# Squares of the first two tiles summed by VectorE, gate factor on ScalarE, paired residuals in a two-layer hybrid trunk

### What does this kernel compute?

```python
def rmsnorm(x, g):
    xf = x.astype(jnp.float32)
    y = xf * lax.rsqrt(jnp.mean(xf * xf, axis=-1, keepdims=True) + RMS_EPS)
    return (y * g.astype(jnp.float32)).astype(x.dtype)
...
    y = merged @ w_out
    x = x + gate_m[:, None] * rmsnorm(y, g_mix_post)

    h2 = rmsnorm(x, g_ff_pre) * (1.0 + scale_f[:, None]) + shift_f[:, None]
    y2 = jnp.square(jax.nn.relu(h2 @ w_ff1)) @ w_ff2
    return x + gate_f[:, None] * rmsnorm(y2, g_ff_post)
```

### Which lines change?

For tiles 0 and 1 of the mixer's output, ScalarE squares each chunk straight from PSUM, VectorE sums the squares, and one matmul with ones takes the sum over partitions; the same is done with the squares of x that normalise the MLP's input. ScalarE evicts these tiles with the gate's factor as scale (before, VectorE took the even chunks and the factor was applied in the residual). VectorE does their residuals two chunks at a time. The tables move the side tasks: the modulation of tile 1 goes from units 34 to 38 (1.5 chunks a unit) to units 38 to 41 (2 chunks a unit). The diff, cut to its core:

```diff
-RES_AT = {("mix", 0): (11, 1), ("mix", 1): (19, 1), ("mix", 2): (47, .6), ("mix", 3): (60, .6),
+RES_AT = {("mix", 0): (11, .7), ("mix", 1): (21, 1), ("mix", 2): (47, .6), ("mix", 3): (60, .6),
           ("ff", 0): (119, .6), ("ff", 1): (133, .6), ("ff", 2): (199, 1), ("ff", 3): (207, 1)}
 SQY_AT = {("mix", 0): (0, 1), ("mix", 1): (8, 1), ("mix", 2): (30, .6), ("mix", 3): (40, .6)}
-SUMMED_Y = {("mix", 2): 46, ("mix", 3): 57}
-SQX_AT = {("f1", 0): (12, 1), ("f1", 1): (21, 1), ("f1", 2): (48, .6), ("f1", 3): (61, .6),
+SUMMED_Y = {("mix", 0): 9, ("mix", 1): 19, ("mix", 2): 46, ("mix", 3): 57}
+SQX_AT = {("f1", 0): (12, .7), ("f1", 1): (25, 1), ("f1", 2): (48, .6), ("f1", 3): (61, .6),
           ("p1", 0): (120, .6), ("p1", 1): (136, .6), ("p1", 2): (200, 1), ("p1", 3): (211, 1)}
-STAT_AT = {("f1", 0): 21, ("f1", 1): 29, ("f1", 2): 64, ("f1", 3): 80,
+STAT_AT = {("f1", 0): 26, ("f1", 1): 35, ("f1", 2): 64, ("f1", 3): 80,
            ("p1", 0): 134, ("p1", 1): 151, ("p1", 2): 209, ("p1", 3): 219}
-SUMMED_X = (("f1", 2), ("f1", 3), ("p1", 0), ("p1", 1))
-RSTD_AT = {("mix", 0): 10, ("mix", 1): 18, ("mix", 2): 47, ("mix", 3): 58,
-           ("f1", 0): 22, ("f1", 1): 30, ("f1", 2): 65, ("f1", 3): 81,
+SUMMED_X = (("f1", 0), ("f1", 1), ("f1", 2), ("f1", 3), ("p1", 0), ("p1", 1))
+RSTD_AT = {("mix", 0): 10, ("mix", 1): 20, ("mix", 2): 47, ("mix", 3): 58,
+           ("f1", 0): 27, ("f1", 1): 36, ("f1", 2): 65, ("f1", 3): 81,
            ("f4", 0): 118, ("f4", 1): 121, ("f4", 2): 198, ("f4", 3): 200,
            ("p1", 0): 135, ("p1", 1): 152, ("p1", 2): 210, ("p1", 3): 219}
-MULT_AT = {("f1", 0): (27, 2), ("f1", 1): (33, 1.5), ("f1", 2): (66, 1.25), ("f1", 3): (82, 1.25),
+MULT_AT = {("f1", 0): (28, 2), ("f1", 1): (37, 2), ("f1", 2): (66, 1.25), ("f1", 3): (82, 1.25),
            ("p1", 0): (146, 1.25), ("p1", 1): (154, 1.25), ("p1", 2): (215, 2)}
-MODU_AT = {("f1", 0): (28, 2), ("f1", 1): (34, 1.5), ("f1", 2): (67, 1.25), ("f1", 3): (83, 1.25),
+MODU_AT = {("f1", 0): (29, 2), ("f1", 1): (38, 2), ("f1", 2): (67, 1.25), ("f1", 3): (83, 1.25),
            ("p1", 0): (147, 1.25), ("p1", 1): (155, 1.25), ("p1", 2): (216, 2)}
 
 
...
-        ysq = tuple(view(M, (32 + 8 * i) * K1, 6 * K1, F32).rearrange("p (n t) -> p n t", n=3) for i in range(2))
-        ysum_bf = tuple(view(M, (38 + 8 * i) * K1, K1, BF16) for i in range(2))
+        ysq_late = tuple(view(M, (32 + 8 * i) * K1, 6 * K1, F32).rearrange("p (n t) -> p n t", n=3) for i in range(2))
+        ysum_bf = (sqy[:, 2, :], sqy[:, 2, :], view(M, 38 * K1, K1, BF16), view(M, 46 * K1, K1, BF16))
+
+        def ysq(t, n):
+
+            if t >= 2:
+                return ysq_late[t - 2][:, n, :]
+            return (relus[1] if t == 1 else xr[:, 0, :], xr[:, 1, :], relus[0])[n]
 
...
-                if what == "mix" and t >= 2:
-                    if k == KD - 1:
-                        out, full = open_bank(("st", l, what, t), b)
-                        e.wait_ge(ysum_ready.sem, ysum_ready[l, t, k])
-                        e.matmul(out[:], lhsT=ones_bf[:], rhs=ysum_bf[t - 2], start=True, stop=True).then_inc(full, 1)
+                if what == "mix":
+                    out, full = open_bank(("st", l, what, t), b)
+                    e.wait_ge(ysum_ready.sem, ysum_ready[l, t, KD - 1])
+                    e.matmul(out[:], lhsT=ones_bf[:], rhs=ysum_bf[t], start=True, stop=True).then_inc(full, 1)
                     return
                 if k == 0:
                     open_bank(("st", l, what, t), b)
-                if what == "f4" and k == 0:
+                if k == 0:
 
                     e.wait_ge(sum_ready.sem, sum_ready[l, t, KD - 2])
                     e.matmul(ps[b][:], lhsT=ones_bf[:], rhs=sum_bf[:, t % 2, :], start=True, stop=False)
                     return
-                if what == "f4":
-                    e.wait_ge(sqf_ready.sem, sqf_ready[l, t, k])
-                    e.matmul(ps[b][:], lhsT=ones_bf[:], rhs=last_sq[:, t % 2, :], start=False, stop=True).then_inc(
-                        banks.full[b], 1)
-                    return
-                e.wait_ge(sqy_ready.sem, sqy_ready[l, what, t, k])
-                n = sqy_ready.at.get((l, what, t, k), 1) - 1
-                mm = e.matmul(ps[b][:], lhsT=ones_bf[:], rhs=sqy[:, n % 3, :], start=k == 0, stop=k == KD - 1)
-                if k < KD - 1:
-                    mm.then_inc(sqy_read.sem, sqy_read.mark((l, what, t, k)))
-                else:
-                    mm.then_inc(banks.full[b], 1)
+                e.wait_ge(sqf_ready.sem, sqf_ready[l, t, k])
+                e.matmul(ps[b][:], lhsT=ones_bf[:], rhs=last_sq[:, t % 2, :], start=False, stop=True).then_inc(
+                    banks.full[b], 1)
 
             def v_unit(l, t, i, hf, pick):
 
...
-                    e.wait_ge(x_ready.sem, x_ready[nl, "mix", t, k])
+                    e.wait_ge(x_ready.sem, x_ready[nl, "mix", t, k | 1 if t < 2 else k])
...
-                if t >= 2:
-                    if k >= 3:
-                        e.wait_ge(ysum_ready.sem, ysum_ready[l, t, k - 2])
-                    e.wait_ge(*banks.released(("y", l, t, k)))
-                    e.activation(out=ysq[t - 2][:, 0 if k == 0 else 1 + k % 2, :], in_=y_of(what, t, k),
-                                 func=AF.Square).then_inc(ysq_ready.sem, ysq_ready.mark((l, t, k)))
-                    return
-                n = sqy_ready.n
-                if n >= 3:
-                    old = squared_y[n - 3]
-                    if old[3] < KD - 1:
-                        e.wait_ge(sqy_read.sem, sqy_read[old])
-                    else:
-                        e.wait_ge(*banks.filled(("st",) + old[:3]))
-                squared_y.append((l, what, t, k))
-                key = ("y", l, t, k) if what == "mix" else ("y2", l, t // 2, k, t % 2)
-                e.wait_ge(*banks.released(key))
-                e.activation(out=sqy[:, n % 3, :], in_=y_of(what, t, k), func=AF.Square).then_inc(
-                    sqy_ready.sem, sqy_ready.mark((l, what, t, k)))
+                if k >= 3:
+                    e.wait_ge(ysum_ready.sem, ysum_ready[l, t, k - 2])
+                elif t == 1 and k > 0:
+                    e.wait_ge(ysum_ready.sem, ysum_ready[l, 0, KD - 1])
+                key = ("y", l, t, k)
+                if t < 2:
+                    e.wait_ge(*banks.filled(key))
+                    src = ps[banks.at(key)][:]
+                else:
+                    e.wait_ge(*banks.released(key))
+                    src = y_of(what, t, k)
+                e.activation(out=ysq(t, 0 if k == 0 else 1 + k % 2), in_=src,
+                             func=AF.Square).then_inc(ysq_ready.sem, ysq_ready.mark((l, t, k)))
 
             summed = []
 
...
                             folded(l, c + 1)
 
             def out_unit(l, t, c):
+                if t < 2:
+                    if (t, c) == (0, 0):
+                        e.wait_ge(mod_ready.sem, mod_ready[l, 2])
+                    square_y(l, "mix", t, c)
+                    key = ("y", l, t, c)
+                    e.activation(out=y_of("mix", t, c), in_=ps[banks.at(key)][:], func=AF.Identity,
+                                 scale=der[:, l, 8 + c:9 + c]).then_inc(banks.release(key), 1)
+                    return
                 if c % 2 == 1:
                     if t >= 2 and c == 1:
                         out_place(e, l, t)
...
                 key = ("f1", l, hf, i)
                 if i == 0:
                     e.wait_ge(bias_ready.sem, bias_ready[l, 3])
+                    e.wait_ge(ysum_ready.sem, ysum_ready[l, 1, KD - 1])
                 else:
                     if i == 1:
                         e.wait_ge(*banks.filled(("st", l) + (("mix", 1), ("f4", 1))[hf]))
...
-            def residual_pair(l, t, k):
-
-                yk, xk = ysl[:, t % 2, k:k + 2, :], x_of(l, "ff", t)[:, k:k + 2, :]
+            def residual_pair(l, what, t, k):
+
+                if what == "ff":
+                    yk = ysl[:, t % 2, k:k + 2, :]
+                else:
+                    yk = y0[:, k:k + 2, :] if t == 0 else y1[k // 4][:, k % 4:k % 4 + 2, :]
+                xk = x_of(l, what, t)[:, k:k + 2, :]
                 if k == 0:
-                    e.wait_ge(rstd_ready.sem, rstd_ready[l, "f4", t])
-                    if t >= 2:
-                        e.wait_ge(x_in[t].sem, x_in[t][l, "ff"])
+                    e.wait_ge(rstd_ready.sem, rstd_ready[l, "mix" if what == "mix" else "f4", t])
+                    if what == "mix" or t >= 2:
+                        e.wait_ge(x_in[t].sem, x_in[t][l, what])
                 e.tensor_tensor(out=yk, in0=yk, in1=ry[:, t % 2, :].unsqueeze(1).broadcast_to([128, 2, TT]),
-                                op=ALU.mult).then_inc(yr_ready.sem, yr_ready.mark((l, "ff", t, k)))
-                e.wait_ge(yr_ready.sem, yr_ready[l, "ff", t, k])
+                                op=ALU.mult).then_inc(yr_ready.sem, yr_ready.mark((l, what, t, k)))
```

(34 more changed lines are left out.)

### Where does the old version spend its time?

The page is one execution under the profiler, slowest core; times in us unless marked ns, Lnnn a source line. Parts: engine busy times, 40 slices in busy tenths (PEclk is TensorE's granted clock), DMA queues, the critical chain, the costliest instruction groups (busy, mean ns, idle before and its releaser), DMA issues.

```text
span 2055.6 us, 32058 instructions; the slowest of 8 cores (2052.9 to 2055.6 us)
## 1 busy us (share of the span) xinstructions
PE 2004.8 (98%) x10030; PEld 954.5 (46%) x10030; DVE 1117.8 (54%) x1632; ACT 1110.5 (54%) x1939; POOL 243.1 (12%) x470
## 2 busy tenths in 40 slices
PE   4999999999999999999999999999999999999998
PEld 1554444444444444444455544444444444444445
DVE  2588767787587400640058887666657771133104
ACT  3789994222487711672138999722237882135412
POOL 4132330000000000000022223200000000000000
PEclk9999999999999999999999999999999999999999
DMA  9412104655355544574331301333543473349343
GB/s 193 122 32 42 22 1 84 108 96 103 103 144 123 106 80 83 108 199 83 72 93 52 54 10 22 58 72 72 91 120 87 99 164 71 73 89 234 68 81 103
DMA packets 29057, 185.93 MB, mean 90 GB/s; under 512 B 3168, under 2 KB 6496, under 8 KB 10336
## 3 DMA queue, kind: packets, MB, share of 16 engines
q0 software_dynamic: 18544, 130.20, 35.0%
q1 hardware_dynamic: 10352, 53.69, 7.7%
HBM read 282.47 MB, written 25.17 MB: 150 GB/s over the span
## 4 chain that ended last, share of the span: by engine, by line
PE 86%; DVE 5%; issue 3%; ACT 3%; DMA 2%; POOL 0%; DVEq 0%; ACTq 0%; POOLq 0%
PE ps L911 20%; PE ps L899 19%; PE ps L852 15%; PE ps L812 5%; PE ps L827 5%; PE ps L763 5%; PE ps L870 5%; PE ps L888 4%; PE ps L753 3%; DMA Y<-w_ada 2%; PE ps L731 2%; DVE Y L1530 1%; PE ps L959 1%; ACT sqx L1013 0%; DVE xr L1670 0%
## 5 line engine op out<-in xcount | busy, mean ns | idle before, releaser
L899 PE MATMUL ps<-H,ring 128*128 128x512 bf16 x2048 | 444.9, 379 | 0.3 <-ACT sqy L1325 0.3
L911 PE MATMUL ps<-M,ring 128*128 128x512 bf16 x1952 | 422.9, 379 | 0.0
L1207 ACT ACTIVATE X<-ps,bias_sb 128x512 bf16<-128x512 f32 (+3 forms) x640 | 359.5, 630 | 26.3 <-PE ps L812 22.2
L852 PE MATMUL ps<-H,ring 128*128 128x512 bf16 x1536 | 362.8, 379 | 0.7 <-DVE M L1688 0.6
L899 PEld LDWEIGHTS ps<-H,ring 128*128 128x128 bf16 x2048 | 200.2, 98 | 242.2 <-issue 1.1
L911 PEld LDWEIGHTS ps<-M,ring 128*128 128x128 bf16 x1952 | 191.0, 98 | 230.3
L1296 ACT ACTIVATE Y<-ps 128x512 f32<-128x512 f32 x192 | 114.3, 597 | 299.3 <-PE ps L852 299.2
L852 PEld LDWEIGHTS ps<-H,ring 128*128 128x128 bf16 x1536 | 149.8, 98 | 178.8 <-issue 1.6
L827 PE MATMUL ps<-X,M 128*128 128x512 bf16 (+3 forms) x640 | 220.8, 347 | 1.4 <-POOL X L2087 1.4
L1844 DVE TENSOR_TENSOR M<-bias_sb 128x512 bf16<-128x512 f32 x128 | 88.4, 691 | 208.8 <-ACT bias_sb L1325 208.6
L1985 POOL DMA_DIRECT2D ring<-w_tiles x92 | 49.0, 533 | 1163.8 <-PE ps L899 428.4
(11 more groups left out here) (182 smaller groups left out, 2205.2 us busy)
## 6 DMA issues: line engine op xcount, KB each, us to landing
ring<-w_tiles POOLq DMA_DIRECT2D x92, 1024.0 KB, 9.2
X<-w_ada POOLq DMA_DIRECT2D x20, 1024.0 KB, 10.2
xmix<-M SPq DMA_DIRECT2D x4, 2048.0 KB, 10.0
xff<-X SPq DMA_DIRECT2D x4, 2048.0 KB, 7.2
X<-xmix SPq DMA_DIRECT2D x4, 2048.0 KB, 14.8
Y<-xT POOLq DMA_DIRECT2D x4, 1024.0 KB, 26.2
X<-xT SPq DMA_DIRECT2D x2, 2048.0 KB, 12.9
M<-xT SPq DMA_DIRECT2D x2, 2048.0 KB, 10.8
```

Of the source, the lines that this page charges most:

```text
L852: mm = e.matmul(out[:], lhsT=k8(s)[:, k, b * 128:(b + 1) * 128], rhs=H[:, t, k, :], start=k == 0, stop=k == KD - 1)
L899: mm = e.matmul(out[:], lhsT=k8(s)[:, k, cc * 128:(cc + 1) * 128], rhs=H[:, hf * 2 + tl, k, :], start=k == 0, stop=k == KD - 1)
L911: mm = e.matmul(out[:], lhsT=k32(s)[:, kc, :], rhs=aT(kc, tl), start=kc == 0, stop=kc == 31)
L1207: e.activation(out=PT[:, n % 8, off:TT], in_=ps[n % 3][:, off:TT], func=AF.Exp, bias=bias_sb[:, g, h, j:j + 1], scale=0.125).then_inc(bank ...
```

### How fast was the old version?

| what | value |
|---|---|
| median of 3 runs | 2057.72 us (2057.32 to 2058.69) |
| profiled execution, its own time | 2057.22 us |
| its span, slowest core | 2055.6 us (cores 2052.9 to 2055.6) |
| granted TensorE clock, by core | 0.995 to 0.999 |
| TensorE busy | 2004.8 us, 98% |
| VectorE busy | 1117.8 us, 54% |
| ScalarE busy | 1110.5 us, 54% |
| chain that ended last | PE 86%, DVE 5%, issue 3%, ACT 3%, DMA 2% |

### Faster or slower?

| what | before | changed |
|---|---|---|
| median of 5 runs | 2057.72 us (2057.32 to 2058.69) | 2108.51 us (2082.18 to 2379.14) |
| ratio | 1 | 1.02, 95% interval 1.0161 to 1.0239 (the runs of 2107 and 2108 us are in it) |
| profiled execution, its own time | 2057.22 us | 2082.18 us |
| its span, slowest core | 2055.6 us | 2080.6 us (cores 2076.0 to 2080.6) |
| granted TensorE clock, by core | 0.995 to 0.999 | 0.988 to 0.993 |

The change made the kernel slower. In some runs of every kernel here, that of before too, two or more cores show a lower granted clock than the others and hold the whole run back, as in four of the five runs of the changed kernel (whether it has more of them than the kernel before is not shown), so from here on a time is that of runs whose cores agree: 2082.18 us here, a single run, 24.5 us or 1.2% over 2057.7.

The account below looks back on a forecast made before the run. TensorE was taken to bound the stretch where projection meets MLP: 2057.7 - 12.1 (matmuls) - 0.8 (short waits) + 13.2 (wait for tile 1's modulation) + 4 (clock) = 2062 us, range 2054 to 2067.

Parts of the forecast that it names:

- the short waits removed: TensorE's two short waits of layer 0, 0.47 and 0.33 us, come from work that moves too: at most 0.8 us gained.
- TensorE bounds the stretch, and 56 matmuls fewer save 12.1 us: Where projection meets MLP, TensorE runs almost without a break; 28 matmuls of 0.216 us fewer a layer save 6.05 us each.
- ScalarE's modulation of tile 1, moved to units 38 to 41: ScalarE's queue there takes 11.7 us against TensorE's 5.2 us, so TensorE waits about 6.6 us a layer, 13.2 us in all.
- The clock behind that wait: After TensorE's wait for tile 1's modulation the granted clock can drop to 1.2 GHz: 2 us a layer, 4 us in all.
- VectorE pays with more additions of 0.68 us, but has idle time in these units.: Where projection meets MLP, VectorE takes on the extra additions in its idle time; no cost in the sum.
- The strongest way to the other side: Modulations interleave with less delay: wait some 4 us a layer, clock stays up, 2053 us; not slower. No separate chance given.

### Why was the prediction wrong?

The main cause of the measured outcome: the change makes TensorE wait three times in each layer, twice for VectorE's last sum of the squares of x (13.9 us in both layers together) and once for ScalarE's modulation of tile 1 (13.8 us), 27.7 us in all, and the granted clock behind the waits is lower, which accounts for another 10.2 us. The 56 matmuls saved and the short waits removed give back only 13.2 us. Two of the three waits, those before the two means of the squares of x, were not in the forecast of 2062 us (2054 to 2067): that is the 13.9 us, with 5.6 us of clock behind them. The run in which all cores agree took 2082.2 us and the median is 2108.5 us, both outside the range.

Point by point (a unit is a step of eight matmuls; all engines follow the same order of units, and TensorE first needs the modulated tile 1 at unit 42):

- **TensorE bounds the stretch, and 56 matmuls fewer save 12.1 us.** Right, as far as it was tested. The profile counts 9974 matmuls after 10030, and with the large waits taken out and 28 of the 56 matmuls still saved the kernel took 5.1 us less than the one before (2048.1 against 2053.2 us, median span of four cores). The Trainium skill, "TensorE: Matmul & The Clock Gate", section "Back-to-back issue gap", has N / 2.4 + 2.5 ns for an isolated matmul, by which I estimate 215.8 ns at 512 columns, and about 131 ns for each matmul of a sustained stream of weight loads and matmuls. Here a sustained stream starts a matmul every 0.216 us (eight in 1.73 us): the trace agrees with the first figure and differs from the second, and the measurement decides.
- **ScalarE's modulation of tile 1, moved to units 38 to 41, makes TensorE wait about 6.6 us a layer at unit 42.** Right: 6.91 us in both layers. Put alone into the kernel before, this move cost 17.7 us (2076.3 against 2058.6 us), with a wait of 6.89 us a layer; in the changed kernel, doing the modulations at units 36 and 37 took the wait from 13.8 to 0.4 us and the time from 2082.2 to 2066.5 us. The forecast had added up ScalarE's queue of these four units to 11.7 us, and the trace has 11.75 us.
- **The clock behind that wait costs 2 us a layer.** Right: 2.4 and 2.2 us.
- **"VectorE pays with more additions of 0.68 us, but has idle time in these units."** This is the step that failed: the sum had no term for VectorE at all. I looked at VectorE's busy time over the stretch and not at its queue. Already in the kernel before it was busy for 16.1 of the 18.0 us around these units, and its copy for unit 22 started 4.1 us after TensorE had done the unit. In the changed kernel that lag is 7.8 us, and the last two sums of tile 0's squares stand behind two residual pairs of tile 1, 2.45 us each, and a copy. The last square was there at 573.5 us, the last sum at 581.4 us, TensorE wanted it at 576.9 us and waited 4.62 us. Before, TensorE took these squares from ScalarE itself, and VectorE's lateness met nothing that TensorE needed at once. With only the sums of x given back to TensorE, at the cost of 28 matmuls, the changed kernel went from 2082.2 to 2069.2 us and both waits were gone, though VectorE was still 6.0 us behind. So it is the sums that tie TensorE to VectorE's queue.
- **The second mean.** It waits 2.60 and 2.06 us, which the forecast did not have either. In layer 0 the last square was done 1.0 us before TensorE wanted the mean, so what came last was VectorE's queue again. ScalarE may square tile 1's x only once tile 0's mean is taken, and stood 6.29 us for it; how much of the second wait that makes, no run took apart. This wait and the lower clock before it trade with each other: the loss of clock between the two means and the second wait are 1.6 + 2.6 and 2.3 + 2.1 us in the two layers, and 1.9 + 2.4 and 2.2 + 2.1 us with the modulations moved earlier, each time 4.2 to 4.4 us. So with a full clock between the means the second wait would probably have been longer by as much, and the 5.6 us of clock are a share in an account, not what a full clock would give back.
- **The strongest way to the other side** was a shorter wait at unit 42, with 2053 us. It did not come; the larger risk lay on the slow side, in a queue that I had said had idle time.

### What carries over to other kernels?

Work moved from the bounding engine to another can make the bounding engine wait for the other's queue: read that queue in the timeline, in order, from the last input to the first use, before calling the engine idle. VectorE's busy share of 54% over the whole kernel does not show that it was 4 us behind in these units before the change and almost 8 us after it. When a table shifts the producer of a tile, add the start-to-start times of everything in the producer's queue until the consumer's unit: here 11.7 us of ScalarE against 5.2 us of matmuls, which gave the wait to 0.3 us a layer. A wait of the bounding engine can cost more than itself: two waits of 6.89 us came with 3.8 us of clock, while waits of 2.16 and 1.81 us cost no clock.

### What did the runs show of the hardware that I had not expected?

- Behind a wait of 2.60 us the granted clock was 0.67, and 16 matmuls took 5.30 us; behind a wait of 2.06 us at the same place in layer 1 of the same execution they took 3.61 us, at 1.00. With the sums of x given back to TensorE there was no wait at that place, and they took 3.62 us.
- The length of a wait does not decide it alone. Early in both kernels TensorE waits 1.51 us for ScalarE's squares. Then come two matmuls with ones and 16 others: the kernel before did these 16 in 3.61 us, at 1.00, and the changed kernel in 5.26 us, at 0.68. What made the difference is open.
